# Decoder-layer kernel on eight cores: one product spreads stacked high and low rows on the short core, and the RG-LRU gate weights come in groups through SyncE's queue

**Trace summary.** One profiled execution on the slowest core, in us unless ns is written; L12 is line 12 of the kernel. 1 busy time (PEld: TensorE's weight loads), 2 busy tenths in 40 slices (PEclk: granted clock), 3 DMA queues, 4 the chain that ended last, 5 costly groups with the idle time before them and its releaser, 6 DMA issues.

```text
span 440.6 us, 5321 instructions; the slowest of 8 cores (438.3 to 440.6 us)
## 1 busy us (share of the span) xinstructions
PE 423.5 (96%) x1902; PEld 236.8 (54%) x1902; DVE 240.6 (55%) x361; ACT 181.3 (41%) x243; POOL 32.4 (7%) x64
## 2 busy tenths in 40 slices
PE   8999799999999999999999999999999999989982
PEld 4786337438556484655656474656563883324320
DVE  3668572663547537374646658656465355974004
ACT  4545442534145444425524554535434527513000
POOL 0230110100101000010101010101010011010000
PEclk9999899999999999999999999999999999999997
DMA  7999999799999999999999999999999999999981
GB/s 226 321 332 331 308 344 336 247 281 334 300 312 335 299 338 324 331 319 297 324 310 343 305 338 285 310 299 298 283 323 336 335 322 324 341 331 325 330 296 57
DMA packets 39797, 135.80 MB, mean 308 GB/s; under 512 B 4731, under 2 KB 6939, under 8 KB 39634
## 3 DMA queue, kind: packets, MB, share of 16 engines
q1 hardware_dynamic: 37074, 131.82, 92.7%
q10 hardware_dynamic: 2544, 3.33, 2.5%
q0 software_dynamic: 144, 0.23, 0.2%
HBM read 134.73 MB, written 0.62 MB: 307 GB/s over the span
## 4 chain that ended last, share of the span: by engine, by line
PE 80%; DMA 7%; DVE 4%; ACT 4%; issue 2%; SPq 1%; ACTq 1%; POOL 0%; DVEq 0%
PE ps L734 34%; PE ps L663 12%; PE ps L665 12%; PE ps L664 12%; DMA sb_long_tail_raw<-row_w 4%; DMA sb_all_raw<-long_x 3%; PE ps L756 2%; PE ps L675 2%; PE ps L676 2%; PE ps L677 2%; PE ps L852 1%; DVE sb_long_conv_x L1132 1%; PE ps L812 1%; DVE sb_long_conv_x_lo L1141 0%; DVE sb_long_val L1250 0%
## 5 line engine op out<-in xcount | busy, mean ns | idle before, releaser
L734 PE MATMUL ps<-sb_all_raw,sb_long_x_own 128*64 128x512 f32 x512 | 115.8, 600 | 0.0
L663 PE MATMUL ps<-sb_long_x_s,sb_long_hi 128*128 128x512 f32 x256 | 103.2, 403 | 1.5 <-DVE sb_long_lo L1083 1.3
L665 PE MATMUL ps<-sb_long_x_s,sb_long_lo 128*128 128x512 f32 x256 | 101.3, 396 | 0.0
L664 PE MATMUL ps<-sb_long_x_s,sb_long_hi 128*128 128x512 f32 x256 | 101.2, 395 | 0.0
L734 PEld LDWEIGHTS ps<-sb_all_raw,sb_long_x_own 128*64 128x64 f32 x512 | 36.8, 138 | 70.1 <-issue 69.7
L663 PEld LDWEIGHTS ps<-sb_long_x_s,sb_long_hi 128*128 128x128 f32 x256 | 48.1, 188 | 23.9 <-issue 7.3
L665 PEld LDWEIGHTS ps<-sb_long_x_s,sb_long_lo 128*128 128x128 f32 x256 | 48.1, 188 | 11.6
L664 PEld LDWEIGHTS ps<-sb_long_x_s,sb_long_hi 128*128 128x128 f32 x256 | 48.1, 188 | 10.9
L1083 DVE TENSOR_TENSOR sb_long_lo<-sb_all_raw,sb_long_hi 128x1024 fp32r<-128x1024 f32 x32 | 39.1, 1220 | 20.6 <-ACT sb_long_hi L887 20.6
L1148 DVE SCALAR_TENSOR_TENSOR sb_long_gx<-sb_long_i_tanh,sb_long_conv_x 128x512 f32<-128x512 f32 x16 | 11.1, 691 | 51.4 <-ACT sb_long_i_tanh L929 51.4
L887 ACT ACTIVATE sb_long_hi<-sb_all_raw 128x1024 fp32r<-128x1024 f32 x32 | 33.4, 1047 | 9.5 <-DMA sb_all_raw<-ub_head 6.0
(11 more groups left out here) (113 smaller groups left out, 417.1 us busy)
## 6 DMA issues: line engine op xcount, KB each, us to landing
sb_all_raw<-row_w SPq DMA_DIRECT2D x184, 512.0 KB, 12.3
sb_all_raw<-ub_w SPq DMA_DIRECT2D x28, 512.0 KB, 12.0
sb_long_tail_raw<-row_w SPq DMA_DIRECT2D x24, 512.0 KB, 17.0
sb_all_raw<-ub_head SPq DMA_DIRECT2D x4, 512.0 KB, 9.6
sb_all_raw<-long_x SPq DMA_DIRECT2D x4, 512.0 KB, 13.5
sb_long_small_raw<-lru_w ACTq DMA_DIRECT2D x15, 128.0 KB, 7.0
sb_all_raw<-x_head SPq DMA_DIRECT2D x2, 512.0 KB, 6.3
sb_all_raw<-next_head SPq DMA_DIRECT2D x2, 512.0 KB, 10.8
```

What stands on the lines that cost most here:

```text
L663: pe.matmul(out, hi, b.x_s[:, k, 0:r.u], start=k == 0, stop=False)
L664: pe.matmul(out, hi, b.x_s[:, k, r.u:], start=False, stop=False)
L665: ins = pe.matmul(out, lo, b.x_s[:, k, 0:r.u], start=False, stop=k == DT - 1)
L734: ins = pe.matmul(out, x, w, start=begin, stop=end)
```

**Starting point.**

| what | value |
|---|---|
| time, median of 3 runs | 443.78 us (443.54 to 458.6) |
| the profiled execution: its time | 442.41 us |
| its span, slowest core (core 3, long) | 440.6 us |
| spans of the other long cores (0, 1, 2, 4, 5, 6) | 440.2, 439.7, 439.7, 440.5, 438.3, 438.4 us |
| span of the short core (7) | 438.9 us |
| core 3: PE, DVE, ACT, POOL busy | 423.5, 240.6, 181.3, 32.4 us |
| core 7: PE, DVE, ACT, POOL busy | 414.9, 346.8, 286.2, 63.3 us |
| core 3: bytes moved, mean rate | 135.80 MB, 308 GB/s |
| core 7: bytes moved, mean rate | 133.84 MB, 305 GB/s |

**Task.**

```python
proj = jnp.einsum('btd,de->bte', x, w_in)          # u_a, gate_a, u_b, gate_b, m_a, m_b
...
y_a = mixed_a * jax.nn.silu(gate_a)                # windows of 2, 4, 8, 16 rows over u_a, then pool_w
...
r = jax.nn.sigmoid(jnp.einsum('btnc,ncd->btnd', xcb, lru_wa).reshape(Bn, T, LRU_WIDTH) + lru_ba)
i = jax.nn.sigmoid(jnp.einsum('btnc,ncd->btnd', xcb, lru_wx).reshape(Bn, T, LRU_WIDTH) + lru_bx)
log_a = (-LRU_C * r.astype(f32)) * jax.nn.softplus(-lru_L.astype(f32))
a = jnp.exp(log_a)
b = jnp.sqrt(-jnp.expm1(2.0 * log_a)) * (i * xc).astype(f32)
_, h = lax.associative_scan(_lin_combine, (a, b), axis=1)
y_b = h * jax.nn.silu(gate_b)
g_a = jax.nn.sigmoid(m_a + b_merge[0])
g_b = jax.nn.sigmoid(m_b + b_merge[1])
merged = (g_a * jnp.einsum('btc,cd->btd', y_a, w_proj_a)
          + g_b * jnp.einsum('btc,cd->btd', y_b, w_proj_b))
out = jnp.einsum('btd,de->bte', merged, w_out)
y = _layernorm(DEEPNORM_ALPHA * x.astype(f32) + out.astype(f32), ln_g, ln_b)
```

**Modification.** On both roles the gate weights come in groups, issued by SyncE between the weight blocks: on long cores up to three tiles at once (384 KB, starting at tiles 0, 3, 6, 9, 12, 14), on the short core two at once (256 KB). A group is requested behind a block of the stream, after a wait for the low part of the last tile of the group before it. `small_raw` has room for a whole group.

On the short core alone: the eight rows of bias and the eight of gamma and beta stand twice in one buffer, high parts above and low parts 64 partitions below, and one product with a column that has two ones adds both, where there were two products; `alpha_i` and `diag` become one buffer; blocks 2 and 4 of `proj_b` are split too; `gate_a` panel 0 moves to the units that go first; the row steps are spread over the ticks by a slightly quadratic rule instead of a linear one; `params` and `keep` are issued by SyncE behind block 9; pooling weights, means and normalisation rows, and the pooling history, are loaded later.

```diff
@@ -74,6 +74,9 @@
+TWICE = OWN // 2 + NORM_ROWS
+LATE_LOADS, HIST_LOADS, SHORT_LOADS = (1, 6), (1, 0), 9
+RAMP = 0.25
...
@@ -81,8 +84,8 @@
-FIRST = [("gate_b", 0, 0), ("u_a", 0, 0), ("u_a", 1, 0)]
-BETWEEN = [("gate_a", 0, 0), ("gate_a", 1, 0), ("mix", 0, 0), ("gate_b", 1, 0), ("mix", 1, 0), *(("m_a", p, 0) for p in range(PANELS)),
+FIRST = [("gate_b", 0, 0), ("gate_a", 0, 0), ("u_a", 0, 0), ("u_a", 1, 0)]
+BETWEEN = [("gate_a", 1, 0), ("mix", 0, 0), ("gate_b", 1, 0), ("mix", 1, 0), *(("m_a", p, 0) for p in range(PANELS)),
...
@@ -122,8 +125,9 @@
+SMALL_LAG = 2
...
-PROJ_B_SPLIT = (1, 3, 5)
+PROJ_B_SPLIT = (1, 2, 3, 4, 5)
...
@@ -172,7 +176,7 @@
-                upto = done + BURSTS[n] if edges else (k - ROWS_FROM + 1) * blocks // ticks
+                upto = done + BURSTS[n] if edges else int(blocks * ((1 - RAMP) * (k - ROWS_FROM + 1) / ticks + RAMP * ((k - ROWS_FROM + 1) / ticks) ** 2) + 1e-6)
...
@@ -381,6 +383,9 @@
+        small_at = {task[1]: i for i, tasks in enumerate(self.behind) for task in tasks if task[0] == "small_hi"}
+        frees = [(j, self.last_use[self.done[before] - 1]) for j, before in sorted(self.raw_before.items()) if before is not None and self.blocks[before][0] != "x"]
+        self.small_behind = {next(j for j, i in frees if i >= small_at[first - 1] + SMALL_LAG): first for first in self.r.small_first[1:]}
...
@@ -434,22 +439,33 @@
+        self.small_first = small_first
+        self.small_slots = max(b - a for a, b in zip(small_first, (*small_first[1:], DT)))
...
-
-LONG = Role("long", SEQ - OWN, HIST + 1, 0, True, False, (), 0, 16, 12, UB_TICKS)
-SHORT = Role("short", 0, 0, 8, False, True, (*ON_X, "proj_a", "proj_b", "out"), 7, 14, 3, UB_TICKS // 2)
+    def small_slot(self, n):
+
+        k = n - max(first for first in self.small_first if first <= n)
+        return slice(k * 2 * P, (k + 1) * 2 * P)
+
+    def small_landings(self, n):
+
+        return 16 * sum(first <= n for first in self.small_first)
+
+
+LONG = Role("long", SEQ - OWN, HIST + 1, 0, True, False, (), 0, 16, 12, UB_TICKS, (0, 3, 6, 9, 12, 14))
+SHORT = Role("short", 0, 0, 8, False, True, (*ON_X, "proj_a", "proj_b", "out"), 7, 14, 3, UB_TICKS // 2, range(0, DT, 2))
...
-    s = {"keep": (P, r.starts), "mean": (P, 2 * GROUPS, r.tok) if r.halves else (r.xo, GROUPS, r.tok)}
+    s = {"lru": (len(r.small_first), P, r.small_slots * 2 * P), "keep": (P, r.starts), "mean": (P, 2 * GROUPS, r.tok) if r.halves else (r.xo, GROUPS, r.tok)}
...
-    s |= {"norm": (NORM_ROWS, 2 * PANEL)}
+    s |= {"norm": (NORM_ROWS if r.halves else TWICE, 2 * PANEL)}
...
@@ -512,8 +528,8 @@
-        region("rows", [("bias", [P, 2, PANEL])], [("rows_lo", [P, 2, PANEL], F32R)])
...
+        b["rows_raw"] = b["yb_s"][0:TWICE, DT // 2:, :].rearrange("p a n -> p (a n)")
...
@@ -602,7 +618,7 @@
-        sp.dma_start(b.small_raw[:, :], io["lru_w"][0]).then_inc(s.small_landed, 16)
+        sp.dma_start(b.small_raw[:, :], io[r.name + "_lru"][0]).then_inc(s.small_landed, 16)
...
@@ -631,6 +647,17 @@
                 sp.dma_start(b.bias[OWN:P, m % 2, :], io["b_merge"][m].partition_broadcast(P - OWN)).then_inc(s.bias_landed, 16)
+
+        if not r.halves and j == SHORT_LOADS:
+            sp.dma_start(b.params[:, :], io["params"]).then_inc(s.params_landed, 16)
+            sp.dma_start(b.keep[:, :], io[r.name + "_keep"]).then_inc(s.keep_landed, 16)
+
+        if j in plan.small_behind:
+            tile = plan.small_behind[j]
+            sp.wait_ge(s.small_lo, tile)
+            group = r.small_first.index(tile)
+            cols = slice(0, ((*r.small_first, DT)[group + 1] - tile) * 2 * P)
+            sp.dma_start(b.small_raw[:, cols], io[r.name + "_lru"][group][:, cols]).then_inc(s.small_landed, 16)
 
...
@@ -772,9 +799,8 @@
-        pick = b.pick[0:NORM_ROWS, lane % NORM_ROWS:lane % NORM_ROWS + 1].to_broadcast([NORM_ROWS, P])
-        pe.matmul(out, pick, b.rows_hi[0:NORM_ROWS, lane // NORM_ROWS, :], start=start, stop=False)
-        return pe.matmul(out, pick, b.rows_lo[0:NORM_ROWS, lane // NORM_ROWS, :], start=False, stop=stop)
+        pick = b.pick[0:TWICE, lane % NORM_ROWS:lane % NORM_ROWS + 1].to_broadcast([TWICE, P])
+        return pe.matmul(out, pick, b.rows[0:TWICE, lane // NORM_ROWS, :], start=start, stop=stop)
...
@@ -891,16 +917,11 @@
-    def small_load(n):
-        if n:
-            act.wait_ge(s.small_lo, n)
-        act.dma_start(b.small_raw[:, :], io["lru_w"][n]).then_inc(s.small_landed, 16)
-
...
-        act.wait_ge(s.small_landed, 16 * (n + 1))
+        act.wait_ge(s.small_landed, r.small_landings(n))
...
-        act.activation(b.small_hi[:, :], b.small_raw[:, :], ACT.Copy).then_inc(s.small_hi, 1)
+        act.activation(b.small_hi[:, :], b.small_raw[:, r.small_slot(n)], ACT.Copy).then_inc(s.small_hi, 1)
...
@@ -1001,21 +1022,25 @@
 
+    def pool_loads():
+
+        act.dma_start(b.mean[:, :, :], io[r.name + "_mean"]).then_inc(s.pool_landed, 16)
+        act.dma_start(b.pool_w[:, :, :, :], io["pool_w"]).then_inc(s.pool_landed, 16)
+        rows = b.bias[0:NORM_ROWS, :, :].rearrange("p a n -> p (a n)") if r.halves else b.rows_raw
+        act.dma_start(rows, io[r.name + "_norm"]).then_inc(s.norm_landed, 16)
+
     def split_rows():
...
         act.wait_ge(s.norm_landed, 16)
-        act.activation(b.rows_hi[0:NORM_ROWS, :, :], b.bias[0:NORM_ROWS, :, :], ACT.Copy).then_inc(s.rows_hi, 1)
+        act.activation(b.rows[0:TWICE, :, :].rearrange("p a n -> p (a n)"), b.rows_raw, ACT.Copy).then_inc(s.rows_hi, 1)
         act.wait_ge(s.ident_landed, 16)
-        act.activation(b.alpha_i[:, :], b.ident[:, :], ACT.Copy, scale=ALPHA).then_inc(s.alpha_ready, 1)
-        act.activation(b.pick[0:NORM_ROWS, :], b.ident[0:NORM_ROWS, 0:NORM_ROWS], ACT.Copy).then_inc(s.pick_ready, 1)
+        act.activation(b.scaled_i[:, :], b.ident[:, :], ACT.Copy, scale=ALPHA).then_inc(s.alpha_ready, 1)
 
...
     if not r.older:
-        act.dma_start(b.params[:, :], io["params"]).then_inc(s.params_landed, 16)
-        act.dma_start(b.keep[:, :], io[r.name + "_keep"]).then_inc(s.keep_landed, 16)
-        small_load(0)
-    do = {"small_load": small_load, "small_hi": small_hi, "copy_ub": copy_ub, "conv_split": conv_split, "gate_tanh": gate_tanh, "decay_parts": decay_parts, "sqrt": sqrt,
+        act.dma_start(b.small_raw[:, :], io[r.name + "_lru"][0]).then_inc(s.small_landed, 16)
+    do = {"small_hi": small_hi, "copy_ub": copy_ub, "conv_split": conv_split, "gate_tanh": gate_tanh, "decay_parts": decay_parts, "sqrt": sqrt,
           "y_b": y_b, "sum": sum_, "use": use, "take": take}
...
@@ -1025,10 +1050,11 @@
         elif i == (plan.at["u_b", *POOL_LOADS] if r.halves else plan.at["u_b", 0, UB_TICKS - 1]):
-            act.dma_start(b.mean[:, :, :], io[r.name + "_mean"]).then_inc(s.pool_landed, 16)
             act.dma_start(b.ident[:, :], io["ident"][0:tok, 0:tok]).then_inc(s.ident_landed, 16)
-            act.dma_start(b.pool_w[:, :, :, :], io["pool_w"]).then_inc(s.pool_landed, 16)
-            act.dma_start(b.bias[0:NORM_ROWS, :, :].rearrange("p a n -> p (a n)"), io[r.name + "_norm"]).then_inc(s.norm_landed, 16)
+            if r.halves:
+                pool_loads()
+        elif i == plan.at["u_b", *LATE_LOADS] and not r.halves:
+            pool_loads()
         elif i == plan.at["u_b", *ROWS_SPLIT] and not r.halves:
...
@@ -1178,7 +1204,7 @@
-                dve.wait_ge(s.states_landed, 16 * 4)
+                dve.wait_ge(s.states_landed, 16 * 2)
...
@@ -1339,8 +1365,12 @@
         elif i == plan.at["u_b", *ROWS_SPLIT] and not r.halves:
+            again = slice(OWN // 2, TWICE)
+            dve.wait_ge(s.ident_landed, 16)
+            dve.tensor_tensor(b.pick[0:TWICE, :], b.ident[0:TWICE, 0:NORM_ROWS], b.ident[0:TWICE, again], ALU.add).then_inc(s.pick_ready, 1)
             dve.wait_ge(s.rows_hi, 1)
-            dve.tensor_tensor(b.rows_lo[0:NORM_ROWS, :, :], b.bias[0:NORM_ROWS, :, :], f32(b.rows_hi[0:NORM_ROWS, :, :]), ALU.subtract).then_inc(s.rows_lo, 1)
+            low = b.rows[again, :, :].rearrange("p a n -> p (a n)")
+            dve.tensor_tensor(low, b.rows_raw[again, :], f32(low), ALU.subtract).then_inc(s.rows_lo, 1)
         for what, *which in plan.behind[i]:
...
@@ -1374,7 +1404,7 @@
-    dve.tensor_scalar(b.diag[:, :], b.ident[:, :], b.shift[:, 0:1], None, ALU.mult).then_inc(s.diag_ready, 1)
+    dve.tensor_scalar(b.scaled_i[:, :], b.ident[:, :], b.shift[:, 0:1], None, ALU.mult).then_inc(s.diag_ready, 1)
...
@@ -1388,7 +1418,7 @@
-        pool.tensor_tensor(b.small_lo[:, :], b.small_raw[:, :], f32(b.small_hi[:, :]), ALU.subtract).then_inc(s.small_lo, 1)
+        pool.tensor_tensor(b.small_lo[:, :], b.small_raw[:, r.small_slot(n)], f32(b.small_hi[:, :]), ALU.subtract).then_inc(s.small_lo, 1)
...
@@ -1437,9 +1468,7 @@
-        pool.dma_start(b.pool_hist[:, :], io[r.name + "_pool_hist"]).then_inc(s.states_landed, 16)
-        pool.dma_start(b.mean_hist[:, :, :], io[r.name + "_mean_hist"]).then_inc(s.states_landed, 16)
```

(40 more changed lines are left out.)

**Outcome.** The edit cost 3.3% of the run time.

| what | before | after |
|---|---|---|
| time, ratio after/before | 1 | 1.033, 95% interval 1.028 to 1.038 |
| median of the runs after | | 458.23 us (456.36 to 458.96) |
| profiled execution: its time | 442.41 us | 457.69 us |
| short core (7), span | 438.9 us | 455.6 us |
| slowest long core, span | 440.6 us (core 3) | 438.9 us (core 4) |

The kernel is slower, and a different core ends it: the short core went from 438.9 to 455.6 us, while the long cores are a little shorter. In all six executions of the changed kernel its short core took 454.3 to 456.8 us.

The account below looks back on a forecast made before the run. The prediction took the long cores to bound the kernel: +0.7 us for the larger first group and -0.3 us for longer rows gave +0.4 us on 443.5 us, so 443.9 us, range 441.8 to 446.2 us.

Parts of the forecast that it names:

- The long cores set the time: Whole kernel: six of seven long cores near or above the short core's 438.9 us, slowest 440.6; short-core gains off the path.
- The short core may gain a few us: Short core, PE full from 300 to 360 us: a cheaper product may gain a few us, not on the ending path.
- The strongest way to a slower kernel: ScalarE's gate-weight rounding: group lands late behind SyncE's backlog; five groups at 2 us give 453 us; slower by over 2%: 0.04.
- The two terms of the long cores: Gate weights on the long cores: +0.7 us at the start and -0.3 us for longer rows, sum +0.4 us.
- a larger first group at the start: Long cores' start: 384 KB instead of 128 KB ahead of the x block in SyncE's queue, 0.9 us, mostly carried through: +0.7 us.
- longer rows: Long cores' gate-weight transfers: same bytes in rows of up to 3 KB instead of 1 KB, less backlog at the end: -0.3 us.

**Why the prediction was wrong.**

The main cause of the slower kernel is ScalarE standing before the rounding of the RG-LRU branch's output. Two more split blocks per `proj_b` panel made it ten channel tiles, instead of six, for which ScalarE waits until VectorE has written the tile's output; it waited 39.3 us for these, against 23.0 us before. With nothing else altered than that VectorE makes this rounding itself, the short core took 436.6 to 438.2 us; that of the changed kernel took 454.3 to 456.8 us, and that of the kernel before 439.8 to 443.2 us on the chip that ran this experiment.

One such wait in the changed kernel, short core, in order of time (start, duration; in brackets the idle time before and what ended it). First ScalarE:

```profile
147.75 4.83 ACT L913 ACTIVATE sb_short_hi<-sb_all_raw 128x1024 fp32r<-128x1024 f32 x5
159.13 0.31 ACT L973 ACTIVATE sb_short_yb_hi<-sb_short_yb_s 128x128 fp32r<-128x128 f32 x1 [6.55 <-DVE sb_short_yb_s L1223]
...
161.12 1.28 ACT L966 ACT_TABLE_LOAD   x1
...
163.07 1.28 ACT L1004 ACT_TABLE_LOAD   x1
164.36 0.63 ACT L1004 ACTIVATE sb_short_tanh_a<-sb_short_val 128x512 f32<-128x512 f32 x1
164.90 1.99 ACT L913 ACTIVATE sb_short_hi<-sb_all_raw 128x1024 fp32r<-128x1024 f32 x2
```

VectorE meanwhile, and then PE:

```profile
155.88 2.35 DVE L1109 TENSOR_TENSOR sb_short_lo<-sb_all_raw,sb_short_hi 128x1024 fp32r<-128x1024 f32 x2
158.15 0.68 DVE L1279 COPY sb_short_val<-ps 128x512 f32<-128x512 f32 x1
158.75 0.21 DVE L1221 SCALAR_TENSOR_TENSOR sb_short_yb_s<-sb_short_root,sb_short_silu_bt 128x64 f32<-128x64 f32 x1
```

```profile
164.06 0.40 PE L750 MATMUL ps<-sb_short_lo,sb_short_x_s 128*128 128x512 f32 x1
167.34 0.76 PE L748 MATMUL ps<-sb_short_hi,sb_short_x_s 128*128 128x512 f32 x1 [2.88 <-DVE sb_short_lo L1109]
167.91 0.63 PE L749 MATMUL ps<-sb_short_hi,sb_short_x_s 128*128 128x512 f32 x1
```

ScalarE ends its last weight block at 152.6 us and stands for 6.55 us, as VectorE does four low parts and some copies that are due before `yb_s` in its own order. Then the gates and two table loads are due, another 5.8 us of ScalarE's queue, and the next weight block is rounded only at 164.90 us, 12.3 us after the last. PE has used up the blocks in store at 164.5 us, stands for 2.88 us, and goes on slowly: a product of the same shape takes 0.63 us, not 0.40. Two stretches of five microseconds, this one and one behind a halt of PE of 4.20 us that ended at 231.4 us:

```profile
165.00:170.00 5.00, 2.65 (x6) 2.15 (x7) 3.40 (x6) 2.48 (x4) 0.00 (x0) 0.67 0.97 298
...
230.00:235.00 5.00, 3.58 (x17) 3.61 (x18) 4.17 (x5) 5.00 (x6) 0.00 (x0) 0.66 0.95 309
```

The mean granted clock is 0.67 and 0.66 there, so part of each stretch was at 1.2 GHz, not 2.4, with a halt of PE just before. The kernel before had full clock from 60 to 380 us on this core. The Trainium skill ("TensorE: Matmul & The Clock Gate", Part 1, the table of the two states) has the same two levels, and says that idle time lowers the clock; the trace agrees. The Trainium skill (the same page, the table of specifications at its head) calls ScalarE's queue strictly first in, first out; the rows of ScalarE above agree, as no weight block is rounded in the 6.55 us.

Step by step:

- **The long cores set the time, so that what the short core does is off the path.** This step failed, and the whole miss with it. The short core had a margin of 1.7 us (438.9 against 440.6 us) and lost 16.7 us. A margin of that size may hide a gain, but not a loss. It wasn't even a safe margin: on another chip the short core ended last in three of four executions of the kernel before (443.2, 442.7 and 439.8 us, where the slowest long core took 441.3, 441.3 and 439.5 us).
- **The short core may gain a few us, as PE is full there and a cheaper product counts.** The worth of a cheaper product was judged by PE alone. What the split blocks ask of ScalarE, a wait in its queue for each tile that feeds a split block, was left out. The cheaper products are used only from 331.3 us on, the first product with `yb_hi` in the changed kernel, but the waits for its rounding begin at 110 us, and PE's 11.0 us were lost from 120 to 280 us. Without those waits a gain of a few us is there: with the rounding on VectorE the short core took 436.6 to 438.2 us against 439.8 to 443.2 us before, and the whole kernel 0.994 of the time before (interval 0.989 to 1.000, so hardly clear of noise). That the split blocks bring it isn't shown: with the old order, ramp and splits, and all the rest of the change kept, the short core was some 3 us shorter as well (435.1 to 438.0 us against 438.9 to 440.8 us).
- **The strongest way to a slower kernel was given as a group of gate weights that lands late, 453 us.** The time was near, the mechanism wrong: ScalarE never stood for gate weights. What grouping did bring is seven waits in SyncE's queue, 51.9 us, with DMA's share at 0.10 behind one of them. With such waits (39.4 us) and the old order, ramp and splits the short core took 435.1 to 438.0 us, without them 435.3 to 437.2 us. In the changed kernel itself ScalarE stood for a weight block for 0.9 us from 120 to 160 us and not at all from 160 to 280 us, PE never stood for a transfer there, and the queue caught up at 396 GB/s behind the stop. SyncE's waits are in part an effect of the main cause: in ScalarE's queue the rounding of the gate weights (at 187.09 us), whose low part SyncE waits for, comes behind that of the branch's output (183.57 us), and SyncE goes on at 188.34 us. With the latter rounding on VectorE SyncE waited only 22.7 us in all. So that run alone doesn't clear them; the comparison with the old order and the trace of the changed kernel do, as far as they go. The changed kernel with these waits alone taken away ran with a lowered clock on the short core each time (0.908 to 0.930), so that case isn't measured.
- **The two terms of the long cores (+0.7 us for a larger first group at the start, -0.3 us for longer rows) summed to +0.4 us; the slowest long core ended 1.7 us earlier.** The direction failed. The two queues of core 4, before and then after (packets, MB, share of 16 engines):

```profile
q1 hardware_dynamic: 37074, 131.82, 92.7%
q10 hardware_dynamic: 2544, 3.33, 2.4%
...
q1 hardware_dynamic: 37794, 133.78, 93.8%
q10 hardware_dynamic: 384, 1.36, 0.9%
```

That is 418.9 of 440.5 us before and 415.6 of 438.9 us after, with 135.80 MB moved in all both times: 3.3 us less, where 0.3 us had been reckoned (0.4 us by the prediction's own rows). On the chip that ran the whole change with the rounding on VectorE, the slowest long core took 438.5 to 439.4 us, against 439.5 to 441.3 us before. That the cheaper transfers are what ended these cores earlier is argued, not shown: no run changed the long cores alone. Of the first term the start shows this much (core 4, before and then after, columns as in the stretches of the short core):

```profile
0.00:30.00 30.00, 27.23 (x91) 18.12 (x92) 16.06 (x19) 15.67 (x17) 9.10 (x13) 1.00 0.89 279
30.00:60.00 30.00, 26.57 (x116) 16.74 (x116) 19.77 (x40) 13.61 (x21) 3.36 (x6) 1.00 1.00 327
...
0.00:30.00 30.00, 25.60 (x85) 17.60 (x86) 15.68 (x18) 14.60 (x16) 7.20 (x13) 0.94 0.91 279
30.00:60.00 30.00, 28.93 (x127) 18.19 (x127) 20.84 (x41) 15.65 (x22) 3.49 (x7) 1.00 0.98 326
```

PE lost 1.6 us in the first 30 us, twice what was reckoned, but it was not full in the next 30 and regained 2.4 us there; core 3 shows the same (1.3 us lost, 2.3 us regained). So the loss at the start was not carried through: by 60 us it had turned into a small gain.

The other parts of the change, on the short core: with the splits undone and all the rest kept the short core took 446.7 to 447.3 us, with the ramp undone 451.7 to 454.6 us, with the order undone 457.3 us, with order and ramp undone and the splits kept 452.5 us, with all three undone 435.1 to 438.0 us. So the splits cost some 9 us with the new ramp and order and some 15 us without them; ramp and order cost some 10 us where the splits are old, and 2 to 4 us where they are new. These runs are from different chips, between which the kernel before differed by up to 2 us, so each of these figures is good to about that. That the parts don't add up would follow if each empties the same store of rounded blocks; this is argued, not shown. The ramp's part fits the same mechanism, as it puts up to 13 blocks between two gate products late in the channel tiles where there were 10 or 11 (and 8 or 9 early), and its cost went too when VectorE did the rounding, with the ramp kept.

What stays open is one stall of PE near the end of the channel tiles, in the changed kernel from 364.2 to 370.0 us:

```profile
370.01 0.49 PE L702 MATMUL ps<-sb_short_conv_x_hi,sb_short_small_hi 128*128 128x152 f32 x1 [5.78 <-DVE sb_short_conv_x_lo L1167]
```

With a clock of 0.83 from 360 to 380 us it makes up the 5.6 us by which PE is less busy there than before, so it is about the rest of the difference. It was 4.0 us with order and ramp undone, 2.1 us with the splits undone and 0.4 us with all three undone, but still 5.0 us with the rounding on VectorE, where the core as a whole was fast. So it isn't the wait for the branch's output, and what makes it was not isolated.

**What to carry to other kernels.**

When one more operand gets split or rounded, price the new instruction on the engine that does it, in that engine's order: what must it wait for, and what stands behind it. Here 0.31 us of work had a wait of 6.55 us ahead of it, and with the 5.8 us of other work behind it the feeder of TensorE made no block for 12.3 us. Here the rounding of what VectorE had just written was better placed on VectorE itself, where it waits for no other engine. And where cores with different roles end within some per cent of each other, predict each role by itself, and take the longer one.

**What the runs showed that was not expected.**

A halt of 2.88 us of PE cost more than itself: behind it products took 0.63 us instead of 0.40, and from start to start six of them took 2.70 us, where six took 1.40 us at full clock. And a stop of nearly all transfers for six microseconds (share 0.10) on the short core cost next to nothing (PE stood for 0.9 us, for a low part), because the blocks that were due had already landed: ScalarE rounded five in a row from 187.40 us on without a wait for one. Of two suspects of like size, 51.9 us of new waits in SyncE's queue and 39.3 us on ScalarE, only the second was shown to bear on the time.
